# Hybrid attention encoder: in each slot of the attention stage, the products with the values are issued ahead of the slot's own transposes

## The diff under test

On TensorE, in each slot, the products with the values of the previous slot's half are issued ahead of the transposes of this slot's own half, not behind them. All other engines keep their order, and no instruction is added or taken away.

```diff
@@ -1735,10 +1735,10 @@
                             pe.wait_ge(w_split, LOADS * l + EXTRA + 2)
                         for slab in (0, 1) if s.first else (2, 3):
                             out_piece(4, slab, 0, slab == 0, False)
+                    if s.values:
+                        values(s.values)
                     if s.half:
                         turn_half(s.half)
-                    if s.values:
-                        values(s.values)
 
                 out_piece(4, 4, 0, False, False)
                 values(slots[-1].half)
```

## What the kernel has to compute

```python
def diff_attention(q, k, v, lam, lam_init, g_sub, slopes):
    ...
        s = jnp.einsum('bqhmd,bkhmd->bhmqk', q[:, q0:kend], k[:, :kend]).astype(jnp.float32) * scale
        ...
        p = jax.nn.softmax(s, axis=-1)
        a = p[:, :, 0] - lam * p[:, :, 1]
        outs.append(jnp.einsum('bhqk,bkhe->bqhe', a.astype(v.dtype), v[:, :kend]))

def sliding_window_sink_attention(q, k, v, sinks, slopes):
    ...
    p = e / (e.sum(axis=-1, keepdims=True) + jnp.exp(sink - m))
    o = jnp.einsum('bnhgqj,bnjhd->bnqhgd', p.astype(v.dtype), vw)

def forgetting_attention(q, k, v, log_f):
    ...
        p = jax.nn.softmax(s, axis=-1)
        outs.append(jnp.einsum('bhqk,bkhd->bqhd', p.astype(v.dtype), v[:, :kend]))
```

## The kernel as it stood

| | us |
|---|---|
| time before, median of 3 runs | 2589.07 (2583.59 to 2593.83) |
| the profiled execution, its time | 2587.97 |
| its span in the trace | 2586.2 |
| PE busy | 2467.8 (95%) |
| VectorE (DVE) busy | 1391.3 (54%) |
| ScalarE (ACT) busy | 1026.3 (40%) |
| GpSimd (POOL) busy | 265.2 (10%) |
| mean granted clock of PE | 0.99 |

### One profiled run, no edit

One profiled execution on the slowest core, in us unless ns is written; L12 is line 12 of the kernel. 1 busy time (PEld: TensorE's weight loads), 2 busy tenths in 40 slices (PEclk: granted clock), 3 DMA queues, 4 the chain that ended last, 5 costly groups with the idle time before them and its releaser, 6 DMA issues.

```text
span 2586.2 us, 32606 instructions
## 1 busy us (share of the span) xinstructions
PE 2467.8 (95%) x12241; PEld 2004.9 (78%) x12241; DVE 1391.3 (54%) x2798; ACT 1026.3 (40%) x1888; POOL 265.2 (10%) x286
## 2 busy tenths in 40 slices
PE   7999999899899999999999999998989999999998
PEld 6877777677788878888878777776778888788886
DVE  5555566557656653333436556666585665433333
ACT  4554445444444441111236445454454443311112
POOL 1111111123000000000221101122210000000011
PEclk9999999899999999999999999999999999999998
DMA  5200000211333343332220010002123333433312
GB/s 173 68 26 25 25 25 25 74 50 49 109 111 98 119 158 98 98 98 90 97 83 26 25 25 25 25 25 90 41 78 110 99 119 115 157 98 94 97 54 82
DMA packets 214469, 199.58 MB, mean 77 GB/s; under 512 B 17270, under 2 KB 185248, under 8 KB 214056
## 3 DMA queue, kind: packets, MB, share of 16 engines
q1 hardware_dynamic: 208600, 181.76, 23.3%
q10 hardware_dynamic: 5712, 15.73, 1.6%
HBM read 151.28 MB, written 46.17 MB: 76 GB/s over the span
## 4 chain that ended last, share of the span: by engine, by line
PE 81%; DVE 7%; issue 5%; ACT 4%; DVEq 1%; DMA 1%; POOL 0%; SPq 0%; ACTq 0%; POOLq 0%
PE ps L1536 48%; PE ps L1798 22%; PE ps L1666 3%; PE ps L1613 3%; PE ps L1696 2%; PE ps L1686 1%; DVE probs L1180 1%; ACT pt_both L838 1%; DVE probs L1208 1%; ACT probs L820 1%; PE ps L1698 1%; DVE pt_both L1231 1%; DMA w_raw<-in_w_down_dram 1%; PE ps L1517 1%; POOL w_lo L681 0%
## 5 line engine op out<-in xcount | busy, mean ns | idle before, releaser
L1536 PE MATMUL ps<-wide_hi,w_hi 128*128 128x512 f32 x2048 | 653.7, 400 | 27.7 <-DVE wide_lo L1421 6.4
L1536 PE MATMUL ps<-wide_lo,w_hi 128*128 128x512 f32 x2048 | 635.7, 392 | 0.0
L1536 PE MATMUL ps<-wide_hi,w_lo 128*128 128x512 f32 x2048 | 634.2, 391 | 0.0
L1536 PEld LDWEIGHTS ps<-wide_hi,w_hi 128*128 128x128 f32 x2048 | 366.9, 189 | 123.3 <-issue 36.4
L1536 PEld LDWEIGHTS ps<-wide_lo,w_hi 128*128 128x128 f32 x2048 | 386.1, 189 | 83.4
L1536 PEld LDWEIGHTS ps<-wide_hi,w_lo 128*128 128x128 f32 x2048 | 386.0, 188 | 83.1
L1427 DVE TENSOR_TENSOR xt<-ps,xt 128x1024 f32<-128x1024 f32 x64 | 78.4, 1224 | 412.5 <-PE ps L1536 412.5
L681 POOL TENSOR_TENSOR w_lo<-w_raw,w_hi 128x256 fp32r<-128x256 f32 x216 | 164.4, 792 | 826.8 <-ACT w_hi L723 826.8
L1231 DVE TENSOR_TENSOR pt_both<-ps,pt_both 128x512 fp32r<-128x512 f32 (+3 forms) x216 | 126.3, 585 | 224.2 <-ACT pt_both L838 223.5
L838 ACT ACTIVATE pt_both<-ps 128x512 fp32r<-128x512 f32 (+3 forms) x216 | 110.4, 511 | 337.9 <-PE ps L1666 337.6
L820 ACT ACTIVATE probs<-probs,neg_max,slope 128x256 f32<-128x256 f32 (+7 forms) x256 | 202.3, 791 | 95.3 <-DVE neg_max L1195 75.2
(11 more groups left out here) (177 smaller groups left out, 3521.7 us busy)
## 6 DMA issues: line engine op xcount, KB each, us to landing
w_raw<-in_w_down_dram SPq DMA_DIRECT2D x128, 256.0 KB, 3.2
a_raw<-in_w_up_dram SPq DMA_DIRECT2D x60, 512.0 KB, 4.3
u_saved<-c_block SPq DMA_DIRECT2D x120, 256.0 KB, 3.3
w_raw<-in_w_in_dram SPq DMA_DIRECT2D x92, 256.0 KB, 3.3
stage<-u_saved SPq DMA_DIRECT2D x32, 512.0 KB, 4.6
ring<-u_saved SPq DMA_DIRECT2D x32, 512.0 KB, 4.5
w_raw<-in_w_out_dram SPq DMA_DIRECT2D x36, 256.0 KB, 3.1
x_saved<-xt ACTq DMA_DIRECT2D x16, 512.0 KB, 2.6
```

Source lines behind the costliest of these rows:

```text
L1536: mm = T.matmul(ps[p][:, bass.ts(t, BANK)], w, h[:, bass.ts(t, BANK)], start=(start and n == 0), stop=(stop and n == 2))
```

## Expected

The prediction took TensorE to bound the two attention stages. Losses of 17 us (split chain), 10 us (slots without a dense piece) and 8 us (folds), less 12 us gained, made 23 us slower: 2611 us, range 2590 to 2642 us.

## Timing with the edit

Slower: a run takes 1.4% more time than it did.

The changed kernel took 2624.12 us (median of 4 runs, 2619.46 to 2628.28), the kernel before 2587.41 us beside it. The ratio is 1.0135, 95% interval 1.0119 to 1.0150: slower by about 35 us.

What follows compares the result with a forecast made beforehand.

Steps and rivals of the forecast that it cites:

- The chain takes 1.96 us and one dense piece gives only 1.76: Hand-over from transposes to values: slots with one dense piece wait 0.2 to 0.3 us each, 17 us over 70 slots.
- About ten slots without a dense piece at 1 us each, 10 us: Same hand-over, in slots with no dense piece to cover it: roughly 1 us of waiting each, 10 us slower.
- The folded sums slip by 8 us: TensorE's waits for VectorE's folded sums, which follow the split: 0.29 us grows by 0.6 us; some 8 us over 32 folds.
- The combined probabilities give back 12 us: TensorE's waits for VectorE's combined probabilities: transposes starting 0.6 to 0.9 us later hide about 12 of 19.7 us.

## Afterwards

### Why the prediction was right, and where its terms were not

The main cause: issuing the values first takes away the slack of the hand-over from the transposes to the values. That chain (PE's transposes, ScalarE's copy, VectorE's split) takes 1.96 us. Between the two PE used to have the previous half's products, the next slot's scores and dense pieces and the next half's transposes; now it has only the scores and dense pieces. In eight slots of a layer it has neither; there PE stands still for up to 1.5 us, and behind some of these waits its clock falls to half. With the old order put back in only these 16 slots of both layers the kernel was 0.71% slower than before and not 1.35%; changed alone they cost 0.33%. With VectorE's split cut from 0.69 to 0.29 us in both kernels, 0.38% was left of the 0.71%.

- Forecast: 23 us slower, 2611 us; measured 2624 us, 35 us slower. The direction and the chain behind it were right, the amount was a third short. At an equal mean clock the loss is some 26 us, close to the 23, and that is in part luck: several terms were off and made up for each other.
- "The chain takes 1.96 us and one dense piece gives only 1.76" was right: in the trace after, the chain takes 1.97 us and the values start 2.02 us after the transposes. As a term, 17 us for 70 slots, it was probably sized too high. With the 16 slots in the old order, the shorter split lowered the loss from 0.71% to 0.38%, so it took away some 9 us, folds included. That is a lower bound, for some waits outlasted the cut: those for the folds were 8.4 us then and 5.9 us in the kernel before with the same cut.
- "About ten slots without a dense piece at 1 us each, 10 us" came out near the truth by two errors. There are eight in a layer, 16 in all, and most had waited before: in one of the second layer 0.97 us became 1.41 us. Changed alone they added 6.7 us to the waits for the split transposes (7.3 to 14.0 us) and cost 9 us; on top of all other slots they cost 17 us, and much of the difference goes with the clock.
- "The folded sums slip by 8 us" was too high: these waits rose from 11.2 to 14.1 us. The forecast's own working does not give the 8 us either, for 32 folds at 0.6 us each would be 19 us, and 8 us is 0.25 us for each.
- "The combined probabilities give back 12 us" had the right mechanism and was a third too high: 19.7 us became 11.4, so 8.3 us. Transposes that start later wait less often and less long for their input (22 waits of at most 1.3 us in place of 25 of at most 1.9 us).
- Left out of the sum was the clock, by the estimate that follows here the largest part of what it fell short. The mean granted clock fell from 0.990 to 0.983, at most 19 us of full-speed time; by executions of one kernel at different clocks, 1.6 to 1.7 us for each 0.001, some 9 of the 35 us go with it, an estimate. The third pair of heads of group A shows it best: in the layer where the clock stayed at about 0.91 the change cost 2.5 us, in the other, where it fell from 0.98 to 0.86, it cost 9.5 us. In the low stretches a pair of dense matmuls took 1.05 us in place of 0.62, the 1.2 GHz level in place of 2.4 GHz. The Trainium skill, "TensorE: Matmul & The Clock Gate", section "What's actually happening", gives TensorE's clock two states, a full and a half level, set by how busy the engine has been. By the two levels the trace agrees, as a window inside such a stretch has 0.50 and the quiet stretches 1.00; by where they lie too, as the low stretches of the attention stages begin in waits of PE or soon behind them.
- Left out, too, was what the later transposes do to the other engines' lists. In the second window pair the split of the projected values came later, PE waited 1.60 us for it in place of 0.93, and the clock fell behind it: 47.3 us in place of 44.7 in one layer, 47.5 in the other. With the old order around the turned slabs the pair took 45.0 us, so some 5 us over both layers come from here.
- A fixed issue cost of the new neighbours on PE was no cause in group A: with the 16 slots put back and the split shortened, three of its four pairs took 60.7, 58.9 and 47.9 us against 60.8, 59.3 and 47.9 in the old order. In the first pair of group C 1.0 us of 2.1 stayed with the shorter split (66.1 us against 65.1), and what that is was not taken apart.

What stays open is why the clock falls where it does. On the whole it follows from the waits: the third pair of group A had clocks of 0.86 to 0.94 in its six appearances with the new order in the 16 slots, and of 0.91 to 1.00 in its ten with the old order there. But two layers that do the same work had 0.92 and 0.86 in one trace, and no run changes the clock by itself. The 9 us rest on a comparison of executions.

### What to carry to other kernels

In a software pipeline over several engines, count for each hand-over what the waiting engine still has to issue in its leanest slot, not in the mean one: 16 of the 214 slots in which the order changed carried up to half of this loss (9 us alone, 17 of 35 us on top of the rest). Subtract what those slots waited before. A swap that starts one group's work earlier starts another's later, and that one may head a longer chain, as the split of the projected values did here. Where waits of about a microsecond lie close together on TensorE, allow for a stretch at half clock behind them. A small piece of independent work in such slots might avoid it; no run here tried that.

### What the hardware showed that was not expected

Short waits were enough for the low clock: behind waits of 1.41 us (0.83 us of waiting lay just before it) and 1.60 us matmul pairs took 1.05 us in place of 0.62, while in the kernel before, waits of 0.97 us and 0.93 us at the same places were followed by full speed; one of 1.11 us, some 15 us later, was not. A difference of 0.7 us in a wait can thus cost several times itself: the second window pair grew by 2.6 us. But the length of a wait does not settle it. The same two waits of 0.83 and 1.41 us in the same slot of the other layer were followed by full speed, a pair of dense matmuls in 0.62 us, and in that layer the clock of the third pair of group A stayed at 0.92, as before, where it fell to 0.86 in the other. Executions of one kernel differ too: four of the kernel after had mean clocks of 0.981 to 0.987 and took 2628.28 to 2619.46 us.
